# Transposing the key pages of a decode step in four row groups of 32 rows

## The edit

A unit's four pages are transposed together. Each 128 x 128 transpose becomes four of 32 rows by 128 columns with a 32 x 32 identity; row group g writes its 32 columns into bank 2 + g, so that all 64 of a unit fill banks 2 to 5. ScalarE empties banks 2 and 3, VectorE banks 4 and 5, one copy of 1024 columns each, reordered so that the transposed keys lie as before. The quarters of the projection now follow each other with, in some units, one token piece between them: `token_major` makes one bank (4 transposes, bank 7) at a time, and its copies are in the same pieces. The last two value pieces come after the loop. Loads and stores of GpSimd are interleaved differently, VectorE takes the projection's half and the scores before the copy, and 24 matmuls at the end whose result nobody reads are gone.

```diff
-                def transposes(u, half):
-
-                    pe.wait_ge(kv_loaded[u % 2][half].sem, kv_loaded[u % 2][half].after(layer, u // 2 + 1))
-                    pe.wait_ge(kt_act.sem, kt_act.after(layer, 2 * u + half))
-                    pe.wait_ge(kt_dve.sem, kt_dve.after(layer, 2 * u + half))
-                    for j in range(2):
+                def transposes(u):
+
+                    pe.wait_ge(kt_act.sem, kt_act.after(layer, u))
+                    pe.wait_ge(kt_dve.sem, kt_dve.after(layer, u))
+                    for j in range(4):
+                        if j % 2 == 0:
+                            pe.wait_ge(kv_loaded[u % 2][j // 2].sem, kv_loaded[u % 2][j // 2].after(layer, u // 2 + 1))
                         for c in range(4):
-                            last = pe.transpose(ps[:, 4 + j, c * P:(c + 1) * P], kv[:, u % 2, 2 * half + j, c * P:(c + 1) * P], ident)
-                    last.then_inc(kv_used.sem, 1)
+                            for g in range(4):
+                                rows, col = slice(32 * g, 32 * g + 32), 32 * (4 * j + c)
+                                last = pe.transpose(ps[:, 2 + g, col:col + 32], kv[rows, u % 2, j, c * P:(c + 1) * P], ident[rows, rows])
+                        if j % 2:
+                            last.then_inc(kv_used.sem, 1)
...
                 for u in range(2 * N_PAGES):
                     m, t = 5 + u // 2, u % 2
-                    transposes(u, 0)
+                    transposes(u)
                     quarter(m, t, 0)
-                    transposes(u, 1)
-                    quarter(m, t, 1)
-                    scores(u)
...
+                    if 3 <= u < 6:
...
+                        token_major(ZK, u - 3, 7).then_inc(tr_done.sem, 1)
...
+                    quarter(m, t, 1)
+                    scores(u)
...
-                def k_transposed(u, half):
-                    if half == 0:
-                        dve.wait_ge(sc_done.sem, sc_done.after(layer, u - 1))
-                    dve.wait_ge(kv_used.sem, kv_used.after(layer, 2 * u + half + 1))
-                    dve.tensor_copy(kT[:, u % 2, 2 * half + 1, :], ps[:, 5, :]).then_inc(kt_dve.sem, 1)
+                def k_transposed(u):
+                    dve.wait_ge(sc_done.sem, sc_done.after(layer, u - 1))
+                    dve.wait_ge(kv_used.sem, kv_used.after(layer, 2 * u + 2))
+                    dve.tensor_copy(kT_rows[:, u % 2, 2:4], ps[:, 4:6, :].rearrange("p g (m t) -> p g m t", m=16)).then_inc(kt_dve.sem, 1)
...
-            def unread(moving):
-
-                for n in range(3):
-                    pe.matmul(ps[:, 4 + n % 2, 0:T], w_hi[:, 0, 0:P], moving, start=True, stop=True, skip_group_check=True)
```

More of the change, by code:

```diff
@@ L253, in trunk @@
         kT = work[:, :, :].rearrange("p s (j n) -> p s j n", j=4)
+        kT_rows = work[:, :, :].rearrange("p s (m g t) -> p s g m t", m=16, g=4)
         probT = wk[:, 0:2048].rearrange("p (g n r) -> p g n r", g=2, n=N_PAGES)
@@ L299, in trunk @@
         sample_copied = signal("sample_copied", 2)
-        tr_done = signal("tr_done", 4)
-        tok_act = signal("tok_act", 3)
-        tok_dve = signal("tok_dve", 1)
+        tr_done = signal("tr_done", 11)
+        tok_act = signal("tok_act", 8)
+        tok_dve = signal("tok_dve", 3)
         kv_stored = signal("kv_stored", 4, 0, 16)
@@ L326, in trunk @@
         kv_used = signal("kv_used", 64, 4)
-        kt_act = signal("kt_act", 32, 1)
-        kt_dve = signal("kt_dve", 32, 1)
+        kt_act = signal("kt_act", 16, 1)
+        kt_dve = signal("kt_dve", 16, 1)
         pv_evac, pv_tr, pv_out = signal("pv_evac", 2), signal("pv_tr", 2), signal("pv_out", 2)
@@ L484, in wait, with load_units @@
                     pool.sem_inc(pool_passed.sem, 1)
-                def load_units(cache, first):
-                    for unit in range(first, first + N_PAGES):
+                def load_units(cache, first, end):
+                    for unit in range(first, end):
                         load_unit(cache, unit)
-                load_units(k_pages, 0)
-                wait(tok_act, 1)
+                load_units(k_pages, 0, 9)
+                wait(tok_act, 3)
                 pool.dma_start(k_prompt[ds(layer, 1), 0].rearrange("l (t p) h d -> p (l t) (h d)", p=P),
@@ L495, in _ @@
                                k_tok[0:TS, 2, :]).then_inc(kv_stored.sem, 16)
-                wait(tok_act, 2)
+                load_units(k_pages, 9, 12)
+                wait(tok_act, 6)
                 pool.dma_start(v_prompt[ds(layer, 1), 0].rearrange("l (t p) h d -> p (l t) (h d)", p=P),
@@ L500, in _ @@
                                v_tok[0:TS, 2, :]).then_inc(kv_stored.sem, 16)
-                load_units(k_pages, 8)
-                load_units(v_pages, 16)
-                load_units(v_pages, 24)
+                load_units(k_pages, 12, 16)
+                load_units(v_pages, 16, 32)
             pool.wait_ge(kv_stored.sem, kv_stored.after(DEPTH - 1, 4))
@@ L639, in _, with token_rows @@
                 qk_root(1)
-                def k_transposed(u, half):
-                    if half == 0:
[L644 to L648, removed]
+                def k_transposed(u):
+                    act.wait_ge(sc_done.sem, sc_done.after(layer, u - 1))
+                    act.wait_ge(kv_used.sem, kv_used.after(layer, 2 * u + 2))
+                    act.activation(kT_rows[:, u % 2, 0:2], ps[:, 2:4, :].rearrange("p g (m t) -> p g m t", m=16), ACT.Copy)\
+                       .then_inc(kt_act.sem, 1)
+                def token_rows(tr, tok, t):
+                    rows = P if t < 2 else TS
                     act.wait_ge(tr_done.sem, tr_done.after(layer, tr))
-                    act.activation(tok[:, 0:2, :], ps[:, 2:4, :], ACT.Copy)
-                    act.activation(tok[0:rows, 2, :], ps[0:rows, 7, :], ACT.Copy).then_inc(tok_act.sem, 1)
+                    act.activation(tok[0:rows, t, :], ps[0:rows, 7, :], ACT.Copy).then_inc(tok_act.sem, 1)
                 def sample_exp(g):
@@ L684, in _ @@
                 for u in range(2 * N_PAGES):
-                    k_transposed(u, 0)
+                    k_transposed(u)
+                    if 3 <= u < 6:
+                        token_rows(u - 2, k_tok, u - 3)
+                    if 6 <= u < 9:
+                        token_rows(u - 2, v_tok, u - 6)
                     if u % 2 == 0:
                         hi_slab(ZIN + 6 + u // 2)
[L688 to L692, removed]
                     if u == 11:
                         sample_exp(0)
-                    if u == 14:
-                        token_rows(P, 4, vr_tok)
+                    if u == 15:
+                        token_rows(10, vr_tok, 0)
+                act.wait_ge(tr_done.sem, tr_done.after(layer, 11))
+                act.activation(vr_tok[:, 1:3, :], ps[:, 4:6, :], ACT.Copy).then_inc(tok_act.sem, 1)
                 def prompt_exp(hb):
@@ L954, in qk_sums, with token_major @@
                     last.then_inc(qk_sum.sem, 1)
-                def token_major(zc, copies=None):
+                def token_major(zc, t, bank, copies=None):
+                    rows = TS if t == 2 and copies is None else P
                     for c in range(4):
[L958 to L964, removed]
@@ L966, in transposes @@
-                def transposes(u, half):
-                    pe.wait_ge(kv_loaded[u % 2][half].sem, kv_loaded[u % 2][half].after(layer, u // 2 + 1))
-                    pe.wait_ge(kt_act.sem, kt_act.after(layer, 2 * u + half))
-                    pe.wait_ge(kt_dve.sem, kt_dve.after(layer, 2 * u + half))
-                    for j in range(2):
-                        for c in range(4):
-                            last = pe.transpose(ps[:, 4 + j, c * P:(c + 1) * P], kv[:, u % 2, 2 * half + j, c * P:(c + 1) * P], ident)
-                    last.then_inc(kv_used.sem, 1)
+                        src = z[:, zc + c, t * P:min(t * P + P, T)] if t < 2 or copies is None else copies[:, c, :]
@@ new lines, in token_major @@
+                        last = pe.transpose(ps[0:rows, bank, c * P:(c + 1) * P], src, ident)
+                    return last
+                def transposes(u):
[4 more added lines that the diff above has]
+                            pe.wait_ge(kv_loaded[u % 2][j // 2].sem, kv_loaded[u % 2][j // 2].after(layer, u // 2 + 1))
+                        for c in range(4):
+                            for g in range(4):
[3 more added lines that the diff above has]
+                            last.then_inc(kv_used.sem, 1)
@@ L976, in scores @@
                 def scores(u):
-                    pe.wait_ge(kt_act.sem, kt_act.after(layer, 2 * u + 2))
-                    pe.wait_ge(kt_dve.sem, kt_dve.after(layer, 2 * u + 2))
+                    pe.wait_ge(kt_act.sem, kt_act.after(layer, u + 1))
+                    pe.wait_ge(kt_dve.sem, kt_dve.after(layer, u + 1))
                     pe.wait_ge(sc_read.sem, sc_read.after(layer, u))
@@ L1013, in _ @@
```

(49 more changed lines are left out.)

## What the kernel has to compute

```python
def moba_sample(q, k_new, v_new, cache_k_l, cache_v_l, page_table):
    Bd, n_pages = page_table.shape                      # 8 sequences, 8 pages of 128 keys
    k_past = cache_k_l[page_table].reshape(Bd, past, H, Dh)   # 8 heads of 64
    v_past = cache_v_l[page_table].reshape(Bd, past, H, Dh)
    k_all = jnp.concatenate([k_past, k_new.astype(k_past.dtype)], axis=1)
    ...
    return moba_core(q, pos, kb, vb, kmean)             # q @ k, top blocks, softmax, @ v
```

## The kernel as it stood

| what | value |
|---|---|
| median of 3 executions | 1397.89 us (1396.79 to 1398.16) |
| the profiled execution | 1392.51 us, its span 1390.8 us |
| TensorE matmul busy | 1373.8 us, 99% of the span |
| TensorE weight load busy | 1305.6 us, 94% (overlaps the matmuls) |
| VectorE, ScalarE, GpSimd busy | 843.1, 661.9, 144.8 us |
| share of TensorE in the chain that ended last | 85% |
| last entry of that chain | the 24 unread matmuls, 1386.57 us to 1390.60 us |

### Profiler output for the unedited kernel

The page is one execution under the profiler, slowest core; times in us unless marked ns, Lnnn a source line. Parts: engine busy times, 40 slices in busy tenths (PEclk is TensorE's granted clock), DMA queues, the critical chain, the costliest instruction groups (busy, mean ns, idle before and its releaser), DMA issues.

```text
span 1390.8 us, 28659 instructions
## 1 busy us (share of the span) xinstructions
PE 1373.8 (99%) x11830; PEld 1305.6 (94%) x11830; DVE 843.1 (61%) x973; ACT 661.9 (48%) x677; POOL 144.8 (10%) x270
## 2 busy tenths in 40 slices
PE   8999999999999999999999999999999999999999
PEld 8999999999777999999999999989987789999999
DVE  6666555556648766665566664555665577666643
ACT  6454446434336564544455444463342464654432
POOL 1000000233233000000000000003423310000000
DMA  8556554787898555555555555547879945555552
GB/s 282 181 181 207 168 194 157 223 267 252 279 329 267 185 174 178 174 178 178 178 182 181 181 172 169 191 161 230 279 243 311 340 160 182 173 176 175 172 185 92
DMA packets 241281, 284.68 MB, mean 205 GB/s; under 512 B 8144, under 2 KB 223808, under 8 KB 241184
## 3 DMA queue, kind: packets, MB, share of 16 engines
q1 hardware_dynamic: 219600, 213.53, 48.2%
q0 software_dynamic: 21216, 69.49, 14.8%
q10 hardware_dynamic: 368, 0.31, 0.1%
HBM read 275.03 MB, written 8.26 MB: 204 GB/s over the span
## 4 chain that ended last, share of the span: by engine, by line
PE 85%; DVE 6%; ACT 4%; DMA 3%; issue 2%; POOLq 0%; POOL 0%; ACTq 0%; DVEq 0%
PE ps L804 24%; PE ps L806 24%; PE ps L805 24%; PE ps L973 4%; DVE w_lo L1374 2%; PE ps L983 2%; PE ps L1060 2%; ACT w_hi L536 2%; DMA kv<-in_cache_v 1%; DMA kv<-in_cache_k 1%; PE ps L959 1%; DVE xT L1383 1%; DMA stage<-in_x_sample 1%; ACT h_hi L545 1%; PE ps L1161 0%
## 5 line engine op out<-in xcount | busy, mean ns | idle before, releaser
L804 PE MATMUL ps<-h_hi,w_hi 128*128 128x288 f32 x2112 | 617.8, 293 | 4.0 <-DVE w_lo L1374 2.5
L805 PE MATMUL ps<-h_hi,w_lo 128*128 128x288 f32 x2112 | 604.0, 286 | 0.0
L806 PE MATMUL ps<-h_lo,w_hi 128*128 128x288 f32 x2112 | 604.0, 286 | 0.0
L1374 DVE TENSOR_TENSOR w_lo<-raw,w_hi 128x2048 fp32r<-128x2048 f32 (+1 forms) x195 | 438.1, 2247 | 205.7 <-ACT w_hi L536 205.7
L536 ACT ACTIVATE w_hi<-raw 128x2048 fp32r<-128x2048 f32 (+1 forms) x195 | 365.3, 1873 | 324.0 <-PE ps L806 320.7
L804 PEld LDWEIGHTS ps<-h_hi,w_hi 128*128 128x128 f32 x2112 | 399.2, 189 | 25.8 <-issue 20.1
L805 PEld LDWEIGHTS ps<-h_hi,w_lo 128*128 128x128 f32 x2112 | 399.4, 189 | 0.6
L806 PEld LDWEIGHTS ps<-h_lo,w_hi 128*128 128x128 f32 x2112 | 399.2, 189 | 0.0
L804 PE MATMUL ps<-arena,w_hi 128*128 128x288 f32 x704 | 201.6, 286 | 0.0
L805 PE MATMUL ps<-arena,w_lo 128*128 128x288 f32 x704 | 201.3, 286 | 0.0
L806 PE MATMUL ps<-arena,w_hi 128*128 128x288 f32 x704 | 201.3, 286 | 0.0
(11 more groups left out here) (227 smaller groups left out, 1317.2 us busy)
## 6 DMA issues: line engine op xcount, KB each, us to landing
raw<-in_w_ffn SPq DMA_DIRECT2D x103, 1024.0 KB, 5.3
raw<-in_w_in SPq DMA_DIRECT2D x44, 1024.0 KB, 6.8
kv<-in_cache_k POOLq DMA_DIRECT2D x128, 256.0 KB, 3.9
kv<-in_cache_v POOLq DMA_DIRECT2D x128, 256.0 KB, 5.1
raw<-in_w_ffn SPq DMA_DIRECT2D x32, 896.0 KB, 4.9
raw<-in_w_o SPq DMA_DIRECT2D x8, 1024.0 KB, 5.2
raw<-in_w_pr SPq DMA_DIRECT2D x8, 512.0 KB, 3.6
raw<-in_w_pa SPq DMA_DIRECT2D x8, 512.0 KB, 5.1
```

The source lines that it names most:

```text
L804: pe.matmul(out, w, x, start=start, stop=False)
L805: pe.matmul(out, wl, x, start=False, stop=False)
L806: return pe.matmul(out, w, xl, start=False, stop=stop)
L1374: dve.tensor_tensor(w_lo[:, at, 0:n], raw[:, at, 0:n], w_hi[:, k % 2, 0:n].bitcast(F32), ALU.subtract)\
```

## On the chip

The kernel now needs 1.5% less time.

The changed kernel took 1374.68 us (median of 4, 1372.12 to 1376.78) against 1397.99 us before: a ratio of 0.985, 95% interval 0.9835 to 0.9866. That is faster by some 19 to 23 us, and outside the predicted range of 1389 to 1425 us.

A forecast was written before the change was run, and what follows sets the result against it. The prediction took TensorE to bound the kernel: +9 us for small transposes, less 3 us for entries and exits, perhaps 2 us of waits and under 0.5 us of unread matmuls, summed to +4 us, 1402 us (range 1389 to 1425).

The forecast's parts named there:

- the weight load sets the pace: Key transposes on TensorE: loading 128 weight columns, not the moving side, makes about 110 ns each; shorter moving side alone saves nothing.
- 32 ns a small transpose, 2.05 us a unit: Key transposes: 64 small ones a unit at 32 ns each take 2.05 us, against 1.76 us before.
- The forecast of +9 us: Key transposes: +0.29 us a unit over 32 units makes the kernel 9 us slower.
- The base: Key transposes before the change: sixteen at about 110 ns, 1.76 us a unit.
- The other way out: Key transposes: four loads overlap fully at 26 ns, 64 take 1.67 us, time near 1390 us; faster given 0.28.
- One entry and exit fewer per unit, 3 us: TensorE around the key transposes: one entry and exit fewer per unit gives back some 0.1 us each, 3 us.
- Waits, 2 us: TensorE's waits before the key transposes: perhaps 2 us more given back.
- The unread matmuls, under 0.5 us: End of the kernel: removing matmuls whose result nobody reads saves under 0.5 us.
- TensorE as the bound: Key stages: TensorE, busy 78.48 of 80 and 88.84 of 90 us, sets the time; only its own queue counts.

## Afterwards

### Why the prediction was wrong

**The main cause.** A unit's transposes take 1.12 us in four row groups where 16 whole ones take 1.72 us; in 32 units that is 19 us of TensorE, the engine that sets the time. With whole transposes put back and all else of the change kept, the kernel took 1388.09 us against the changed kernel's 1374.68 us (ratios of 0.995 and 0.985 to the kernel before, each beside its own runs of it). So some 13 of the 19 us reached the time: 4.5 us became waits, and about 1.6 us went with the clock, which fell to its lower level for some 3 us behind the longest of them.

**The step that failed: "the weight load sets the pace".** The prediction put the 110 ns of a whole transpose down to its weight load, which the change asks for four times as often, and concluded that a shorter moving side saves nothing. The runs show the opposite. With 96 rows, and so 96 moving columns, a whole transpose fell to 82.5 ns; with 96 weight columns it stayed at 107 ns, though the record of a load fell only there (126 ns, against 140 ns with 96 rows and 141 ns whole). The moving side set the pace, 0.84 ns a column, with the load hidden behind it. Cutting those columns and giving them to four groups is thus just what could help.

**How the reading went astray.** The evidence was another operation: plain float32 matmuls of 128 weight columns and 32 moving ones, 112 ns apart, so their loads seemed to cost that. That these have the spacing of a whole transpose does not make the limit the same. The trace of the kernel before already told the two apart: a load of a transpose lasts 141 ns, one of those matmuls 191 ns (first the transposes, then those matmuls: count | busy us, mean ns | idle).

```profile
L973 PEld LDWEIGHTS ps<-const,kv 128*128 128x128 f32 x512 | 56.8, 141 | 9.4 <-issue 6.7 <-DMA kv<-in_cache_k 2.6
...
L1011 PEld LDWEIGHTS ps<-z,q_blocks 128*128 128x128 f32 x32 | 3.7, 191 | 0.4 <-issue 0.4
```

Equal spacing of two operations is no evidence of an equal limit.

**The term that was mis-sized by it: 32 ns a small transpose, 2.05 us a unit.** It was set between 41 ns (plain float32 products of 32 rows) and 26 ns (plain float32 scores in column groups), again from plain matmuls. Measured were 17.5 ns and 1.12 us. The forecast of +9 us was in truth (1.12 - 1.72) x 32 = -19 us against whole transposes with the rest of the change in place. The base was sized a little high as well: 1.76 us a unit, where the trace of before has 0.80 us from the first start of a half to the next product, or 0.85 us where the half follows the scores, 1.60 to 1.65 us a unit.

**What limits the new form.** The shapes of the table fit one rule, worked out from the runs: a row group takes the longer of its load, about 0.55 ns a weight column (70 ns for 128), and its moving columns, 0.84 ns each; the groups go side by side. Measured is the time from the first start to the next product, shared out over the transposes.

| shape | load, moving (ns) | groups | rule | measured |
|---|---|---|---|---|
| whole | 70, 107 | 1 | 107 | 107.5 |
| 96 rows | 70, 81 | 1 | 81 | 82.5 |
| 96 weight columns | 53, 107 | 1 | 107 | 107 |
| 64 rows | 70, 54 | 2 | 35 | 35.6 |
| 32 rows | 70, 27 | 4 | 17.5 | 17.5 |
| 24 rows | 70, 20 | 4 | 17.5 | 17.3 |
| 32 rows, 96 weight columns | 53, 27 | 4 | 13.2 | 13.9 |

0.84 is taken from the first line and 70 from the fifth; the other five are the test. It also says why four groups gain no more than two: both are limited by loads, 70 ns a group, and two groups of 64 rows took 1371.66 us, no slower.

The 70 ns hold an end of the burst. Where a wait had split a unit of the changed kernel, its last 32 transposes took 0.62 us to the next product, and 64 take 1.12 us: 15.6 ns each, or about 62 ns a load in each of four groups, and 0.12 us once. Two groups of 64 rows give the same (16 took 0.64 us, 32 took 1.14 us: 31 ns each).

Two things stay open. The table would also fit loads that go one after the other, 17.5 ns for every 32 rows. The load records speak for loads side by side, as they last the same whatever the rows (138 ns with 32, 139 with 64, 141 with 128), but no run was made to part the two. And the rule does not give the order by groups: eight in a row for one group came 40 ns apart, not 70. Runs of neighbouring groups may have overlapped. That taking turns is what gives the full rate is shown all the same: with that order a unit took 2.56 us instead of 1.12 us and the kernel 1421.95 us, in one execution.

The Trainium skill, TensorEngine Tiling (Array Packing), section Tiling Modes, says that tiles load weights and multiply in parallel. The trace agrees in that the work of different groups overlaps: the same 64 transposes took 1.12 us in turn and 2.56 us one group after the other. The Trainium skill, TensorE: Matmul & The Clock Gate, section LDWEIGHTS (loading the stationary operand), says that a load goes by its columns and not by its rows, and prices 128 columns at 128 / 1.2 = 107 ns, an estimate. The runs agree on the first, since 24 rows took as long as 32 and 96 columns less; on the second they differ for transposes, 70 ns at most by the rule above, and the measurement decides.

**The other way out.** The prediction did name full overlap of the four loads as the way to a faster kernel, near 1390 us. That row groups overlap came true, but this way kept the load as what limits a whole transpose too, and so had almost nothing to win by it (1.67 against 1.76 us a unit). Its 26 ns was no floor, and the kernel is 15 us faster than that.

**One entry and exit fewer per unit, 3 us: not found.** A half of the old unit took 1.00 us from its first start to the second product behind it, or 1.06 us where it follows the scores; both together 2.00 to 2.06 us with two first products of 0.12 us in it, so 1.75 to 1.81 us of their own. Sixteen whole ones together took 1.93 us with one first product in it, 1.81 us. Merging alone saves TensorE nothing.

**Waits, 2 us: the right kind, then given back.** Before, TensorE waited 4.9 us at the transposes for copies and key pages. With whole transposes and the rest of the change in place that wait is gone. With the faster transposes 4.3 us are back in another form, 2.1 us for key pages and 2.2 us in which the trace shows nothing that was waited for, and the waits at the scores rose from 0.6 to 1.1 us. The sum is 5.5 us before and 5.4 us after.

**The unread matmuls, under 0.5 us: a little more.** Before, the span ended 1390.8 - 1387.88 = 2.9 us after the last output transfer was issued, with these matmuls still running until 1390.6; after, 1373.0 - 1370.94 = 2.1 us. That is 0.9 us less.

**TensorE as the bound: right.** It is busy 99% of the span before and after, and the changed order of a unit's 64 transposes, 1.44 us longer in each of 32 units, 46 us together, went with a time that is 47 us longer.

### What to carry to other kernels

To say which side of a matmul sets its pace, compare the same kind of operation with one side changed; a plain float32 matmul and a transpose have different loads, even at the same shape and spacing. Transposes whose moving side is longer than their load gain from row groups, until the loads are the limit: two groups of 64 rows reach that here, and four bring no more. Put the groups in turn, a bank for each as here, and expect part of the gain to come back: as waits that longer transposes had hidden, and as a lower clock behind such a wait.

### What the runs showed of the hardware

- A moving column of a float32 transpose costs 0.84 ns (107.5 ns for 128, 82.5 ns for 96), twice that of the projection's products, which start 0.12 us apart with 288 columns (0.42 ns) at the same granted clock.
- In four row groups a transpose, with its own load of 128 weight columns, takes 17.5 ns of a unit's time, and 13.9 ns with 96 weight columns. So issuing a load and a matmul was no limit down to 13.9 ns.
- The order of instructions over row groups (and so of their banks) is worth more than a factor of two: 17.5 against 40 ns.
- ScalarE and VectorE copied 1024 reordered columns from two banks in the time of straight ones (VectorE 1223 and 1224 ns, ScalarE 1024 and 1023 ns).
- The granted clock fell to its lower level in the middle of the kernel, behind a wait of 1.80 us and 64 small transposes (products 0.24 instead of 0.12 us apart until 304.39 us, about 1.6 us lost), and with the groups one after the other also right behind a unit's transposes without any wait (0.62 from 284 to 288 us).
